# Two heads' values in one bank, experts found in every group at once, and copies moved ahead on ScalarE

### What is the reference?

```python
# routing: the group with the largest logit, then the two best of its eight experts
g_logits = jnp.einsum('nd,dg->ng', t, w_group)
grp = jnp.argmax(g_logits, axis=-1)
g_gate = jnp.take_along_axis(jax.nn.softmax(g_logits, axis=-1), grp[:, None], axis=-1)
e_logits = jnp.einsum('nd,gde->nge', t, w_router)
e_logits = jnp.take_along_axis(e_logits, grp[:, None, None], axis=1)[:, 0]
top_vals, top_idx = lax.top_k(e_logits, EXPERT_TOP_K)
gates = g_gate * jax.nn.softmax(top_vals, axis=-1)
expert_id = grp[:, None] * EXPERTS_PER_GROUP + top_idx

# second model, each of two layers
x = _layer_norm(alpha * x + 0.5 * _swiglu(x, ffn_w_gu[l, 0], ffn_w_down[l, 0]), ln_g[l, 0], ln_b[l, 0])
mix = _token_mixers(x, ...)      # 4 windowed, 4 latent, 4 axial, 4 differential heads: softmax(q k) v
x = _layer_norm(alpha * x + mix, ln_g[l, 1], ln_b[l, 1])
x = _layer_norm(alpha * x + 0.5 * _swiglu(x, ffn_w_gu[l, 1], ffn_w_down[l, 1]), ln_g[l, 2], ln_b[l, 2])

# a differential head has two softmaxes: w = p[:, :, 0] - lam * p[:, :, 1]
```

### What was edited?

Routing: the two best experts are found in all four groups, without the group's mask, while the group itself is found with instructions put between them; the mask is multiplied in last. The values for the gates are masked after the first one-hots, and the exponentials on ScalarE follow a copy that stood behind them. First SwiGLU: the low part of its first tile is made half by VectorE and half by GpSimd; ScalarE's four copies of x come ahead of the split of the second tile; dummy products are left out, and the sums' banks are cleared around the transposes. Heads: the values of a pair go to the two halves of bank 4, one VectorE instruction scales both (a differential pair: one scales, one adds), the work between takes banks 5 and 7 in turn, and the last values come ahead of the first output products. One norm's dummy products go from six to two.

```diff
@@ -431,6 +433,9 @@
...
         units2 = [units2[n] for n in order]
+        OUT_AT = [(n * 64 if n < 4 else 768 + (n - 4) // 2 * 64 if n < 12 else 512 + (n - 12) * 64 if n < 16
+                   else 256 + (n - 16) * 64) for n in order]
+        halves = tmp2[:, 1024:1280].rearrange("p (u i d) -> p u i d", u=2, i=NT)
@@ -444,6 +449,8 @@
...
         PAIRS2 = UNITS2 // 2
+        VALUES2, OTHER2 = 4, (5, 7)
+        CAT2 = (7, 5, 7, 5)
         DIFF_DONE = order.index(11) + 1
@@ -642,7 +649,7 @@
...
-            pe.wait_ge(r_ok, 2)
+            pe.wait_ge(r_ok, 1)
             pe.matmul(bank[RANK][:, 0:NE], before[:], chosen[:, 0], start=True, stop=True)
@@ -758,13 +765,13 @@
...
             act.activation(squared[:], x[:, 1], ACT.Square, accum_out=ss[:, 1:2]).then_inc(sumsq, 1)
-            act.wait_ge(r_ok, 1)
+            act.wait_ge(gcol_ps, 1)
+            act.activation(gcol[:].rearrange("p j a k -> p (j a k)"), bank[5][:, 0:3 * LAYERS * 2 * KD], ACT.Copy).then_inc(gcol_ok, 1)
+            act.wait_ge(r_ok, 2)
             act.wait_ge(pow_ok, 14)
...
             ins.then_inc(r_ex, 1)
-            act.wait_ge(gcol_ps, 1)
-            act.activation(gcol[:].rearrange("p j a k -> p (j a k)"), bank[5][:, 0:3 * LAYERS * 2 * KD], ACT.Copy).then_inc(gcol_ok, 1)
@@ -810,36 +817,62 @@
...
             gd, ratio = exps[:, :, 0:NG], exps[:, :, NG]
-            gkey = gs[:, 24:32].rearrange("p (t g) -> p t g", t=NT)
-            top_g, top_k = gs[:, 32:34], gs[:, 34:36]
-            v1, v2, ggate, p1, p2 = (gs[:, c:c + 2] for c in (36, 38, 40, 42, 44))
-            desc_g = desc[:, 0:NG].unsqueeze(1).to_broadcast([P, NT, NG])
+            ggate, p1, p2 = (gs[:, c:c + 2] for c in (40, 42, 44))
+            tops = small[:, 92:108].rearrange("p (v t g) -> p v t g", v=2, t=NT)
+            top_k = small[:, 108:116].rearrange("p (t g) -> p t g", t=NT)
+            tops_in = gs[:, 24:28].rearrange("p (v t) -> p v t", v=2)
...
+            def by_group(t):
+                return t.rearrange("p t (g e) -> p t g e", g=NG)
...
             dve.wait_ge(r_ps, 1)
-            logits = bank[LOGITS][:, 0:P].rearrange("p (t n) -> p t n", t=NT)
-            gl, el = logits[:, :, 0:NG], logits[:, :, NG:NG + NE]
...
-            def first_max(top, key_, vals, order, n, onehot):
...
-                st.link(dve.tensor_reduce(top, vals, X, ALU.max))
-                st.link(dve.tensor_tensor(key_, vals, bc(top, n), ALU.is_equal))
-                st.link(dve.tensor_tensor(key_, key_, order, ALU.mult))
-                st.link(dve.tensor_reduce(top_k, key_, X, ALU.max))
-                st.link(dve.tensor_tensor(onehot, key_, bc(top_k, n), ALU.is_equal))
...
-            first_max(top_g, gkey, gl, desc_g, NG, gkey)
-            st.then(dve.tensor_tensor(gd, gl, bc(top_g, NG), ALU.subtract))
...
-            st.link(dve.tensor_scalar(gkey, gkey, -1.0, -NEG, ALU.add, ALU.mult))
-            em4 = em.rearrange("p t (g e) -> p t g e", g=NG)
-            st.link(dve.tensor_tensor(em4, el.rearrange("p t (g e) -> p t g e", g=NG), bc(gkey, EG), ALU.add))
-            first_max(v1, key, em, desc_e, NE, first)
-            st.link(dve.scalar_tensor_tensor(em, first, NEG, em, ALU.mult, ALU.add))
-            first_max(v2, key, em, desc_e, NE, second)
-            dve.tensor_tensor(ratio, v2, v1, ALU.subtract).then_inc(r_ok, 1)
-            dve.tensor_tensor(chosen, first, second, ALU.add).then_inc(r_ok, 1)
...
-            dve.wait_ge(r_ok, 2)
+            el = bank[LOGITS][:, 0:P].rearrange("p (t n) -> p t n", t=NT)[:, :, NG:NG + NE]
...
+            gl = bank[LOGITS][:, 0:P].rearrange("p (t n) -> p t n", t=NT)[:, :, 0:NG]
+            key_g = small[:, 132:140].rearrange("p (t g) -> p t g", t=NT)
+            top_g, top_kg = small[:, 140:142], small[:, 142:144]
+            desc_g = desc[:, 0:NG].unsqueeze(1).to_broadcast([P, NT, NG])
...
+            def eq_top(vals, top):
+                return dve.tensor_tensor(by_group(key), by_group(vals), bc(top, EG), ALU.is_equal)
...
+            def ordered():
+                return dve.tensor_tensor(key, key, desc_e, ALU.mult)
...
+            def onehot(dst):
+                return dve.tensor_tensor(by_group(dst), by_group(key), bc(top_k, EG), ALU.is_equal)
...
+            st.link(dve.tensor_reduce(tops[:, 0], by_group(el), X, ALU.max))
+            st.link(eq_top(el, tops[:, 0]))
+            st.link(ordered())
+            st.link(dve.tensor_reduce(top_k, by_group(key), X, ALU.max))
+            st.link(onehot(first))
+            st.link(dve.scalar_tensor_tensor(em, first, NEG, el, ALU.mult, ALU.add))
+            st.then(dve.tensor_reduce(tops[:, 1], by_group(em), X, ALU.max))
+            st.link(dve.tensor_reduce(top_g, gl, X, ALU.max))
+            st.then(eq_top(em, tops[:, 1]))
+            st.link(dve.tensor_tensor(key_g, gl, bc(top_g, NG), ALU.is_equal))
+            st.then(ordered())
+            st.link(dve.tensor_tensor(key_g, key_g, desc_g, ALU.mult))
+            st.then(dve.tensor_reduce(top_k, by_group(key), X, ALU.max))
+            st.link(dve.tensor_reduce(top_kg, key_g, X, ALU.max))
+            st.then(onehot(second))
+            st.link(dve.tensor_tensor(group_mask, key_g, bc(top_kg, NG), ALU.is_equal))
+            st.link(dve.tensor_tensor(key, first, second, ALU.add))
+            dve.tensor_tensor(by_group(chosen), by_group(key), bc(group_mask, EG), ALU.mult).then_inc(r_ok, 1)
...
+            def of_group():
...
+                for v in range(2):
+                    st.then(dve.tensor_tensor(tops[:, v], tops[:, v], group_mask, ALU.mult))
+                    st.then(dve.tensor_tensor(by_group((first, second)[v]), by_group((first, second)[v]), bc(group_mask, EG), ALU.mult))
+                st.then(dve.tensor_tensor(gd, gl, bc(top_g, NG), ALU.subtract))
+                st.sync()
+                st.link(dve.tensor_reduce(tops_in, tops, X, ALU.add))
+                dve.tensor_tensor(ratio, tops_in[:, 1], tops_in[:, 0], ALU.subtract).then_inc(r_ok, 1)
...
+            dve.wait_ge(r_ok, 1)
             dve.wait_ge(r_ps, 2)
@@ -861,6 +894,7 @@
...
             rows_of(0, 0, 0)
+            of_group()
             dve.wait_ge(r_ps, 3)
@@ -928,7 +962,9 @@
...
                 ins.then_inc((x0_ok, x_ok)[i], 1)
-            dve_first(dve, 0)
+            dve.wait_ge(wh_ok, 1)
+            dve.tensor_tensor(wlu[0][:, 0:D], ring[:, ring_tile(0):ring_tile(0) + D], whu[0][:, 0:D].bitcast(F32),
+                              ALU.subtract).then_inc(wl_ok, 1)
@@ -1102,7 +1138,7 @@
...
                 if i == 1:
-                    pe_keep(pe, 3, 6)
+                    pe_keep(pe, 3, 2)
                     pe.wait_ge(var_ok, at_var)
@@ -1140,8 +1176,11 @@
...
             if g == 0:
-                pe_tiles_T(pe, x, tb, (x0_ok, 3), (x_ok, 3), keep=4)
-                clear_sums(pe)
+                pe.wait_ge(x0_ok, 3)
+                for b in range(2):
+                    pe.matmul(bank[b][:], zeros[:, 0:P], zeros[:], start=True, stop=False, skip_group_check=True)
+                pe_tiles_T(pe, x, tb, (x0_ok, 3), (x_ok, 3), keep=0)
+                pe.matmul(bank[2][:], zeros[:, 0:P], zeros[:], start=True, stop=False, skip_group_check=True).then_inc(f_dn, 1)
             elif f == 1:
@@ -1183,6 +1222,8 @@
...
                     for n, k in enumerate(2 * q + h for q in order for h in range(2)):
+                        if g == 0 and not low_x and k == KD // 2:
+                            pe.wait_ge(wp_ok, 1)
                         if low_x and n % 2 == 0:
@@ -1275,11 +1316,11 @@
...
             if g == 0:
-                act_second(act, 0)
                 for j in range(4):
...
                        .then_inc(xh_ok, 1)
+                act_second(act, 0)
                 act_high_down(act, 0)
@@ -1361,6 +1402,7 @@
...
             dve.wait_ge(wh_ok, g * FFN_W + 3)
+            dve.wait_ge(wp_ok, 1)
             ffn_low(dve, 0, 0, True, wl_ok)
@@ -1703,34 +1745,37 @@
...
                     if u == 2:
+                        pe.wait_ge(t_out, tb + 7)
+                        pe.wait_ge(rope_ok, l * 2 + 1)
+                        group(3, 5)
+                    if u == 3:
                         pe.wait_ge(t_out, tb + 9)
-                        pe.wait_ge(rope_ok, l * 2 + 1)
-                        group(3, 7)
-                    if u == 3:
-                        pe.wait_ge(t_out, tb + 10)
                         group(4, 7)
...
                         pe.wait_ge(d_land[s], landed)
+                        pe.wait_ge(t_out, tb + 10)
+                        queries(0, 5)
+                    if u == 5:
                         pe.wait_ge(t_out, tb + 11)
-                        queries(0, 7)
-                    if u == 5:
-                        pe.wait_ge(c_a, l * 2 + 1)
                         queries(1, 7)
                     if u == 6:
+                        pe.wait_ge(c_a, l * 2 + 1)
+                        keys_values(0, 5)
```

(117 more changed lines are left out.)

### Where does the old version spend its time?

How to read it: one execution, slowest core, us unless ns; L and a number is a source line. 1 busy time by engine, 2 the same in 40 slices (tenths; PEclk the granted TensorE clock), 3 DMA queues, 4 the chain that set the end, 5 groups by cost and what they waited for, 6 DMA issues and landing times.

```text
span 1720.1 us, 29742 instructions
## 1 busy us (share of the span) xinstructions
PE 1570.1 (91%) x11784; PEld 1200.5 (70%) x11793; DVE 941.3 (55%) x1553; ACT 620.2 (36%) x963; POOL 222.3 (13%) x243
## 2 busy tenths in 40 slices
PE   9989999767577677999999999999999999999998
PEld 6778985333233323688888788888888887788887
DVE  5575543111111111577786767777777776677767
ACT  5465431100010010344443743334433444643342
POOL 0232110000000000100015331000110105421001
PEclk9999999888888868899999999999999999999999
DMA  9514579999999999975545155533745445065511
GB/s 395 197 72 153 193 308 407 426 426 426 425 426 426 425 426 426 370 273 183 185 167 210 40 203 202 192 123 136 300 183 187 170 193 196 27 242 191 190 37 50
DMA packets 61111, 421.65 MB, mean 245 GB/s; under 512 B 7024, under 2 KB 16080, under 8 KB 17360
## 3 DMA queue, kind: packets, MB, share of 16 engines
q1 hardware_dynamic: 59280, 409.13, 60.1%
q10 hardware_dynamic: 1728, 11.03, 1.8%
HBM read 419.08 MB, written 1.05 MB: 244 GB/s over the span
## 4 chain that ended last, share of the span: by engine, by line
PE 70%; DMA 10%; SPq 7%; DVE 5%; issue 4%; POOL 2%; ACT 2%; DVEq 0%; POOLq 0%; ACTq 0%
PE bank L1174 17%; PE bank L1225 12%; DMA ring<-in_we 10%; PE bank L1176 9%; PE bank L2276 7%; SPq L2124 6%; PE bank L2205 5%; PE bank L701 3%; PE bank L1588 2%; PE bank L2302 2%; PE bank L675 2%; PE bank L730 2%; PE bank L1195 1%; PE bank L1163 1%; PE bank L720 1%
## 5 line engine op out<-in xcount | busy, mean ns | idle before, releaser
L1174 PE MATMUL bank<-xhl,whu 128*128 128x512 f32 x1280 | 451.9, 396 | 0.0
L1176 PE MATMUL bank<-xhl,wlu 128*128 128x256 f32 x1280 | 357.5, 279 | 0.0
L1174 PEld LDWEIGHTS bank<-xhl,whu 128*128 128x128 f32 x1280 | 240.3, 188 | 57.9
L1176 PEld LDWEIGHTS bank<-xhl,wlu 128*128 128x128 f32 x1280 | 241.1, 188 | 3.3
L997 DVE TENSOR_TENSOR wlu<-ring,whu 128x2048 fp32r<-128x2048 f32 x84 | 192.5, 2292 | 43.9 <-ACT whu L992 43.9
L992 ACT ACTIVATE whu<-ring 128x2048 fp32r (+1 forms) x88 | 167.2, 1903 | 2.7 <-DMA ring<-in_wf 2.7
L997 DVE TENSOR_TENSOR wld<-ring,whd 128x1024 fp32r<-128x1024 f32 x80 | 98.9, 1236 | 113.3 <-ACT whd L992 113.3
L701 PE MATMUL bank<-ring,xg 128*32 128x256 f32 x1424 | 104.5, 433 | 38.1 <-DMA ring<-in_we 38.1
L992 ACT ACTIVATE whd<-ring 128x1024 fp32r (+1 forms) x80 | 84.8, 1061 | 128.5 <-PE bank L1225 128.5
L1297 ACT ACTIVATE sg<-sg 128x256 f32<-128x256 f32 x80 | 33.5, 418 | 265.9 <-DVE sg L1382 265.9
L2276 PE MATMUL bank<-ring_r,xTh 128*128 128x512 f32 x384 | 109.8, 397 | 4.6 <-DVE ring_r L530 2.5
(11 more groups left out here) (404 smaller groups left out, 2739.3 us busy)
## 6 DMA issues: line engine op xcount, KB each, us to landing
ring<-in_we SPq DMA_DIRECT2D x141, 1024.0 KB, 26.8
ring<-in_wf SPq DMA_DIRECT2D x88, 1536.0 KB, 6.5
ring<-in_w SPq DMA_DIRECT2D x52, 1024.0 KB, 5.0
more<-in_we SPq DMA_DIRECT2D x51, 1024.0 KB, 25.7
ring<-in_w SPq DMA_DIRECT2D x32, 256.0 KB, 3.7
ln<-in_ln ACTq DMA_DIRECT2D x6, 1024.0 KB, 5.6
bias<-in_bias ACTq DMA_DIRECT2D x2, 2048.0 KB, 10.2
bias<-in_bias SPq DMA_DIRECT2D x1, 2048.0 KB, 20.0
```

Of the source, the lines that this page charges most:

```text
L1174: pe.matmul(into[:].rearrange("p (a s) -> p a s", a=2), whu[p][:, cols], xhl[:, :, k], start=(k == 0), stop=False, skip_group_check=True)
L1176: ins = pe.matmul(into[:, 0:S], wlu[p][:, cols], xh[:, k], start=False, stop=(k == KD - 1), skip_group_check=True)
```

### How long did it take before?

| | |
|---|---|
| median of three runs | 1721.68 us |
| profiled execution, its span | 1721.88 us, 1720.1 us |
| busy: TensorE, VectorE, ScalarE, GpSimd | 91%, 55%, 36%, 13% |
| mean rate of the weights from memory | 245 GB/s |
| TensorE busy from 943 to 965 us, 965 to 982 us, 982 to 992 us (heads of the first layer) | 21.12, 16.98, 8.75 us |
| waits of TensorE for weights of the experts, in all | 95.5 us |
| wait of TensorE for the chosen experts, once | 1.1 us |
| longest idle time of GpSimd in those heads | 16.4 us |

### Did it help?

Change in run time: +0.51%.

The changed kernel takes 1731.26 us (median of six runs, 1728.65 to 1733.59) against 1721.72 us before in the same comparison: ratio 1.0051, 95% interval 1.0041 to 1.0061. It is slower by half a per cent. Its six times fall into two groups, 1728.65 to 1729.63 us and 1732.89 to 1733.59 us; the profiled execution, 1733.42 us with a span of 1731.6 us, belongs to the upper one.

The account below looks back on a forecast made before the run. TensorE was taken to bound the kernel nearly everywhere, the weight stream the expert loop. Routing -0.3, first FFN +2.2, heads -1.0 and norms -0.6 summed to +0.3 us, so no change: 1722.0 us, range 1717.5 to 1725.5.

Parts of the forecast that it names:

- Heads: Both layers' heads: last values fill TensorE's 0.84 us wait for GpSimd, whose next piece holds later products; gain 0.5 us each.
- First SwiGLU: First FFN: ScalarE's split moved behind its copies delays the second tile from 712.89 to about 715 us; lost about 2.2 us.
- Halving VectorE's share of the first tile's low part: First FFN: with VectorE's subtraction halved and fewer dummy products in the transposes, first products start about 0.9 us earlier.
- Routing: Routing chain of 4.7 us: ranks come about 0.9 us earlier, put-off work takes most back; gain 0.3 us.
- The norm's dummy products: Norm: four dummy products fewer help only until the normalised second row is there; gain 0.3 us twice.
- The way out to 1717.0 us: Pairs let TensorE run closed through both head stages, second tile's wait shrinks below 1 us; chance of faster 0.2.

### Why was the prediction wrong?

The forecast was no change, +0.3 us in sum and 1722.0 us (1717.5 to 1725.5); measured were 1731.26 us. In the profiled execution the loss is 6.1 us at the first SwiGLU, where 2.2 were forecast, and 6.0 us in the heads of both layers, where a gain of 1.0 was forecast; the norms give back 0.5 us of it, where 0.6 were forecast.

**The main cause** is two changes of order. One makes ScalarE's split of the first SwiGLU's second weight tile, and GpSimd's 6 us of work behind it, come too late for TensorE; the other lets a VectorE subtraction behind the heads block the GpSimd one that TensorE needs next. With that split put back ahead of ScalarE's copies of x the kernel took 1725.88 us; with the last heads' values put back behind the first output products 1723.99 us; with both 1720.88 us, beside 1722.32 us for the kernel before. All of the loss lies in these two.

**Heads: this step failed.** It said that the last values would fill the 0.84 us in which TensorE waited for GpSimd, that GpSimd's next piece would hold the products after that, and counted a gain of 0.5 us in each layer. Measured was a loss of 3.0 us in each, from the norm before the heads to the norm behind them (in the first layer 124.72 us before, 127.73 after). The step took GpSimd's duration as given. But ScalarE's split of the third output chunk waits for the last values and for GpSimd's rounding of the second chunk. With the values early it starts as soon as that rounding ends; VectorE's subtraction of the third chunk then begins while GpSimd has its own for the second chunk half done, and GpSimd's four pieces take 7.05 us instead of 5.02. TensorE then waits 2.62 us, and behind that wait its granted clock stood at 0.50 (1.2 GHz) from 1008 to 1010 us. That the overlap is the cause was shown by holding VectorE back until GpSimd had ended: the pieces took 5.05 us, and the kernel 1724.18 us, 7.1 us less, with the early values kept. With the values put back behind the first output products the stretch takes 124.16 us, so the early values cost 3.6 us a layer. In an execution where the early values met no fall of the clock it took 126.19 us: 2.0 us are GpSimd's delay, and 1.5 us the clock behind it. The Trainium skill, page "SBUF — State Buffer", section "Who interferes with whom", states that a VectorE instruction with two SBUF inputs contends with a GpSimd instruction that reads SBUF, and that "Issue order, not op shape, decides who blocks." The traces agree with both: VectorE's subtraction alone takes 2.29 us. Where it came in the middle, it took 2.79 us, and GpSimd lost 2.0 us; where it came at GpSimd's last piece, it was VectorE alone that lost 0.9 us (3.21 instead of 2.29).

**First SwiGLU: the mechanism was right, its size was not.** The moved split was to end at 709.3 us and the second tile to start at about 715 us, 2.2 us late, with TensorE idle for some 3 us. The split ended at 711.1 us, the tile started at 717.38 us, 4.49 us late, and the wait was 3.42 us. Where the combine products ahead ran at full clock, as in the run in which VectorE was held back in the heads and this order was kept, the tile started at 715.40 us: the forecast was good to 0.4 us there, and 2.1 us of the profiled execution's delay are the clock in those products. What the sum had no term for is the clock behind the idle time: the second tile's products took 7.27 us instead of 5.80. From the combine products to the second weight's products it was 18.69 us before; with VectorE held it was 22.72 us, and with the values put back, where this wait stood as well, 23.78 us. So the term was 4.0 to 5.1 us in traces with undisturbed combine products, not 2.2.

Another part of this step held only in part. Halving VectorE's share of the first tile's low part was to bring the first products about 0.9 us earlier. Counted from the start of the combine products, they came 0.11 us earlier with the split put back, 0.35 with VectorE held in the heads and 1.05 with the values put back, the three runs in which those products had the full clock. VectorE's half took 1.22 us where GpSimd's had ended and 1.51 to 2.29 us where the two met, beside 2.28 us for the whole before: the same meeting as in the heads.

**Routing: right in size on TensorE, wrong at the end, and without weight.** The chain was to be about 0.9 us shorter; from the first reduction to the rank products it took 3.74 us instead of 4.73. The work put off was to take most of this back, leaving 0.3 us; the first expert products started 9.49 us behind the router's instead of 10.48, so nothing was taken back here. The experts wait for weights all the same: their combine products started at 699.90 instead of 700.00 us.

**The norm's dummy products: right.** 0.3 us in each layer were forecast; between the first and second transposes of the norm behind the heads it takes 2.71 us instead of 3.03.

**The way out to 1717.0 us** needed pairs that let TensorE run closed through the heads, and a wait at the second tile under 1 us. With both orders put back that wait is gone, but the heads' stretch takes only 0.6 us less in a layer than before, and the kernel 1720.88 us.

### What carries over to other kernels?

When an instruction is moved earlier, ask what its end releases on the other engines and what that will run beside. Here values that filled a gap of 0.84 us released a VectorE subtraction into the middle of a GpSimd one that TensorE needed next, and cost 3 us a layer; a wait for the right moment gave it back. A short idle stretch of TensorE should be priced together with the products behind it, which may run at half clock, and before a copy is moved ahead of another, ask what hangs on the one that goes behind: here 6 us of GpSimd's work did.

### What did the hardware show that was not expected?

Not every short wait is followed by a lower clock. With ScalarE's split put back, TensorE waited 2.50 us for GpSimd in the first layer and 2.63 us in the second. The granted clock stayed at 1.00 behind the first and fell to 0.50 behind the second. The rows give a stretch, its length, the busy us of TensorE, its weight loads, VectorE, ScalarE and GpSimd, and then, third from the end, the granted clock:

```profile
1000.00:1004.00 4.00, 3.91 (x17) 3.23 (x18) 3.71 (x2) 4.00 (x4) 0.00 (x0) 1.00 0.61 261
...
1508.00:1510.00 2.00, 2.00 (x6) 1.54 (x6) 2.00 (x2) 2.00 (x2) 0.00 (x0) 0.50 0.78 332
```

From norm to norm the first layer lost 1.5 us (126.19 against 124.72 us) and the second 2.9 us (127.71 against 124.77), so the fall of the clock is worth about 1.5 us there. The combine products, too, took 3.67 us in four of the traces and 5.77 and 5.46 us in two. In all six traces the granted clock changes between its two levels in the expert loop just ahead, from 690 to 700 us: in the two it had fallen to 0.50 by 698 to 700 us, in the others it stood at or rose to 1.00 there. Whether this alone makes the two groups of times of the changed kernel, 4 us apart, stays open, because only one of those runs left a trace.

GpSimd's blocked pieces are recorded as longer busy time, and not as a wait: of the four, which together took 7.05 us, one took 3.31 us and the shortest 1.27 us. The list of waits shows it only on TensorE.
